# A macaron block on eight cores: another order of norm and adaptive scale in the first stage, and low parts of pieces on one engine

## The diff under test

The sum of squares is taken per token (a column for each token tile), its root inverted there, and a diagonal matrix spreads it again into a row for every partition; x is multiplied by it before the adaptive scale is known. All eight blocks of the first 16 columns of `mod` are summed by TensorE, in two halves of four blocks; two product steps stand between the blocks of the second half. VectorE alone makes the blocks, differences and all low parts of the sets; the scheme's signs change with the weight sums on GpSimd. Two gate additions stand among the sets. In the last part VectorE subtracts whole pieces. x is laid out in DRAM with the token half outside.

```diff
-SEQ = [(0, 0), (0, 1), (1, 0), (1, 1)] + [(r, j) for r in (0, 1) for j in range(2, 7)]
+SEQ = [(0, 0), (1, 0), (0, 1), (1, 1)] + [(r, j) for r in (0, 1) for j in range(2, 7)]
+ADA_ORDER = (0, 1, 4, 5, 2, 3, 6, 7)
...
+        ada_row_ps = [psG[0:1, 1, 1, 0:ADA_W], psU[0:1, 512:512 + ADA_W]]
+        sq0 = [psG[:, 0, 0, :], psG[:, 0, 1, :], psG[:, 1, 0, :]]
...
@@ SyncE @@
             sp.dma_start(par[:], a["par"]).then_inc(s_par, 16)
-            sp.dma_start(kst[:, 0:K_PERSIST], a["table"][:, 0:K_PERSIST]).then_inc(s_table, 16)
             for t in range(2):
                 for kh, block in enumerate(((x_b11, x_b12), (x_b21, x_b22))):
-                    sp.dma_start(block[t][:], a["x"][:, 4 * kh:4 * kh + 4, half(t)]).then_inc(s_x[t], 16)
-            for q in range(ADA_FIRST):
-                sp.dma_start(ada_start[q][:], a["w_ada"][q]).then_inc(s_ada[q], 16)
+                    sp.dma_start(block[t][:], a["x"][:, t, 4 * kh:4 * kh + 4]).then_inc(s_x[t], 16)
+                if t == 0:
+                    sp.dma_start(kst[:, 0:K_PERSIST], a["table"][:, 0:K_PERSIST]).then_inc(s_table, 16)
             load_pair(0)
+            for i in range(ADA_FIRST // 2):
+                load_ada_start(i)
             load_pair(1)
+            for i in range(ADA_FIRST // 2, ADA_FIRST):
+                load_ada_start(i)
...
@@ TensorE @@
+            def token_sum(t):
+                pe.wait_ge(s_acc, 8 * t + 8)
+                for c in range(4):
+                    at = 512 * t + P * c
+                    ins = mm(psS[:, 512 * t + c:512 * t + c + 1], acc0[:, at:at + P], ones[:, 0:1], start=True, stop=True)
+                ins.then_inc(s_ms, 1)
+
+            def rstd_row(t):
+                pe.wait_ge(s_rstd, t + 1)
+                mm(psS[:, half(t)], ones, flat(diag0[:]), start=True, stop=True).then_inc(s_row0, 1)
...
-            for t in range(2):
-                norm_sum(0, t)
-            for e in range(0, ADA_FIRST, 2):
-                ada_row_sum(e + 1)
-                ada_sum(e)
-                if e:
-                    ada_turn(e - 1)
-            ada_turn(ADA_FIRST - 1)
+            token_sum(0)
+            rstd_row(0)
+            token_sum(1)
+            for i in range(ADA_FIRST):
+                ada_row_sum(i)
+                if i == 0:
+                    rstd_row(1)
+                if i % 4:
+                    ada_turn(i - 1)
+                if i % 4 == 3:
+                    ada_turn(i)
+                if i in (4, 5):
+                    pair_step(i - 4, 0)
...
@@ product of pieces @@
                 pe.wait_ge(p_lo_dve, p + 1)
-                pe.wait_ge(p_lo_pool, p + 1)
...
@@ ScalarE @@
+            group_hi(0, 0)
+            ada_row_copy(0)
+            group_hi(0, 1)
+            ada_row_copy(1)
+            group_hi(0, 2)
+            ada_row_copy(2)
+            group_hi(0, 3)
+            ada_row_copy(3)
+            set_hi(0, "B11", x_b11, 4)
+            ada_row_copy(4)
+            set_hi(4, "Y1", y1, 4, scale1)
+            snapshot(0, 0)
+            ada_row_copy(5)
+            group_hi(1, 0)
+            ada_row_copy(6)
+            ada_row_copy(7)
+            set_hi(1, "B21", x_b21, 4)
+            set_hi(2, "T2", t2, 2)
+            set_hi(3, "T3", t3, 2)
+            snapshot(1, 0)
+            set_hi(5, "T4", t4, 2)
+            set_hi(6, "B22", x_b22, 2)
...
@@ VectorE @@
+            def ada_half(h):
+                dve.wait_ge(s_ada_mm, 4 * h + 4)
+                m, u, q = (x.rearrange("p (s d) -> p s d", s=2)[:, :, 4 * h:4 * h + 4] for x in (mod[:, 0:16], psU[:, 0:16], par[:, 0:16]))
+                v.tensor_tensor(m, u, q, ALU.add).then_inc(s_ada_done, 1)
+                dve.wait_ge(s_ada_done, h + 1)
+                v.scalar_tensor_tensor(scale1[:, 4 * h:4 * h + 4], ..., ALU.add, ALU.mult).then_inc(s_cols, 1)
+            def norm_x(t, kh):
+                dve.wait_ge(s_row0, t + 1)
+                for d in range(4 * kh, 4 * kh + 4):
+                    x = x_block(d, t)
+                    v.tensor_tensor(x, x, psS[:, half(t)], ALU.mult).then_inc(s_x0, 1)
+            def whole(x, kh, ready):
+                dve.wait_ge(s_x0, ready)
+                for k in range(4):
+                    d = 4 * kh + k
+                    v.tensor_scalar(x[:, k], x[:, k], scale1[:, d:d + 1], mod[:, SH1 + d:SH1 + d + 1], ALU.mult, ALU.add).then_inc(s_t, 1)
...
+                    if (t, d) == (1, 3):
+                        spread_rstd(0)
+            norm_x(0, 0)
+            spread_rstd(1)
+            norm_x(1, 0)
+            for k in range(4):
+                dve.wait_ge(s_x0, 5 + k)
+                v.tensor_tensor(y1[:, k], x_b12[:, k], x_b11[:, k], ALU.subtract).then_inc(s_t, 1)
+            norm_x(0, 1)
+            ada_half(0)
+            whole(x_b11, 0, 4)
+            set_lo(0, x_b11, 4)
+            norm_x(1, 1)
+            for k in range(4):
+                v.scalar_tensor_tensor(s_lo[4][:, k], y1[:, k], scale1[:, k:k + 1], s_hi[4][:, k].bitcast(F32), ALU.mult, ALU.subtract).then_inc(s_set_lo, 1)
+            ada_half(1)
+            whole(x_b21, 1, 12)
+            set_lo(1, x_b21, 4)
+            whole(x_b22, 1, 16)
+            for k in range(4):
+                v.scalar_tensor_tensor(t2[:, k], y1[:, k], scale1[:, k:k + 1], x_b22[:, k], ALU.mult, ALU.subtract).then_inc(s_t, 1)
+            gate0_add(0)
+            set_lo(2, t2)
+            for q in range(2):
+                both = slice(2 * q, 2 * q + 2)
+                v.tensor_tensor(t3[:, both], t2[:, both], x_b11[:, both], ALU.add).then_inc(s_t, 2)
+            gate0_add(1)
+            set_lo(3, t3)
+            for q in range(2):
+                both = slice(2 * q, 2 * q + 2)
+                v.tensor_tensor(t4[:, both], x_b21[:, both], t2[:, both], ALU.add).then_inc(s_t, 2)
+            set_lo(5, t4)
+            set_lo(6, x_b22)
...
             def piece(p):
                 dve.wait_ge(p_hi_done, p + 1)
-                w = width(p) * 5 // 8
+                w = width(p)
...
@@ GpSimd @@
-            for e in range(0, ADA_FIRST, 2):
-                pool.wait_ge(s_ada[e], 16)
-                src = ada_start[e][:, 4:8]
-                g.tensor_tensor(src, src, c_act[:, 4:8].unsqueeze(2).to_broadcast([P, 4, ADA_W]), ALU.mult).then_inc(s_ada_p, 1)
             weight_sums(0)
...
+            for gr in range(4):
+                group_lo(0, gr)
             weight_sums(1)
+            group_lo(1, 0)
...
-            def piece(p):
-                pool.wait_ge(p_hi_done, p + 1)
-                w = slice(width(p) * 5 // 8, width(p))
-                g.tensor_tensor(p_lo[p % RING][:, w], p_raw[p % RAW_RING][:, w], p_hi[p % RING][:, w].bitcast(F32),
-                                ALU.subtract).then_inc(p_lo_pool, 1)
```

More of the change, by code:

```diff
@@ L55 @@
 ADA_ALL = 9 * D // ADA_W
-ADA_ROWS = ADA_FIRST // 2
 ADA_PER = 2
@@ L78 @@
 ADDED = {s: i + 1 for i, s in enumerate([s for s in SEQ if s[1] in (1, 4, 5)])}
-GROUPS_FIRST = [(0, 0), (1, 0), (0, 1), (0, 2), (0, 3)]
+GROUPS_FIRST = [(0, 0), (0, 1), (0, 2), (0, 3), (1, 0)]
 GROUPS = GROUPS_FIRST + [(r + 1, GROUP[j]) for r, j in SEQ if j in GROUP_END and r + 1 < FT and (r, j) != (0, 1)]
 SPLIT = {x: i + 1 for i, x in enumerate(GROUPS)}
-T1_DONE, T2_DONE, T3_DONE, T4_DONE = 4, 8, 12, 16
+SET = {j: 4 * i for i, j in enumerate((0, 4, 1, 2, 3, 5, 6))}
+WHOLE = {name: 4 * i for i, name in enumerate(("Y1", "B11", "B21", "B22", "T2", "T3", "T4"))}
+ADA_ORDER = (0, 1, 4, 5, 2, 3, 6, 7)
 HALF = ROPE // 2
@@ L327, in kernel_program @@
         s_lo = [sb(f"set_lo{j}", 96 + 16 * j, [4, 512], F32R) for j in range(7)]
[L328 to L332, removed]
+        x_b11, x_b12 = sb("x_b11", 136, [4, 512]), sb("x_b12", 152, [4, 512])
+        x_b21, x_b22 = sb("x_b21", 168, [4, 512]), sb("x_b22", 192, [4, 512])
+        y1, t2, t3, t4 = (sb(n, kb, [4, 512]) for n, kb in (("y1", 80), ("t2", 184), ("t3", 144), ("t4", 176)))
+        acc0 = sb("acc0", 160, [T])
         ada = [sb(f"ada{j}", kb, [4, ADA_W]) for j, kb in enumerate((14, 18, 82))]
@@ L336, in kernel_program @@
         g1, up1, up0 = (sb(n, kb, [512]) for n, kb in (("g1", 76), ("up1", 78), ("up0", 80)))
-        ada_start = [sb(f"ada_start{j}", kb, [8, ADA_W]) for j, kb in enumerate((88, 96, 104, 112, 120, 128, 136, 160))]
-        ada_row = sb("ada_row", 66, [ADA_ROWS * ADA_W])[0:1]
+        ada_start = [sb(f"ada_start{j}", kb, [8, ADA_W]) for j, kb in enumerate((104, 112, 120, 128, 144, 176, 184, 104))]
+        ada_row = sb("ada_row", 66, [ADA_FIRST * ADA_W])[0:1]
+        diag0 = sb("diag0", 74, [4, P])
         SLOTS_R, SLOTS_L = (120, 128, 136, 148, 156, 164, 176, 184), tuple(range(24, 88, 8))
@@ L514, in kernel_program @@
             "side_hi_done", "side_lo_done", "side_used", "side_read"))
-        p_hi_done, p_lo_dve, p_lo_pool, p_used = (sem(n) for n in (
-            "piece_hi_done", "piece_lo_vector", "piece_lo_gpsimd", "piece_used"))
```

(113 more changed lines are left out.)

121 lines of the change are left out of this document (57 added, 64 removed).

## What the kernel has to compute

```python
mod = (silu(c) @ w_ada + b_ada).reshape(b, 9, D_MODEL)        # D_MODEL = 1024, SEQ = 1024
sh1, sc1, g1, sh2, sc2, g2, sh3, sc3, g3 = [mod[:, i] for i in range(9)]
h = rmsnorm(x, norm1_w) * (1 + sc1) + sh1
x = x + 0.5 * g1 * swiglu(h, ffn1_w_gu, ffn1_w_down)          # D_FF = 2816, float32
h = rmsnorm(x, norm2_w) * (1 + sc2) + sh2
x = x + g2 * hybrid_mixer(h, ...)                             # attention and SSD, gated
h = rmsnorm(x, norm3_w) * (1 + sc3) + sh3
x = x + 0.5 * g3 * swiglu(h, ffn2_w_gu, ffn2_w_down)
return rmsnorm(x, final_norm_w)
```

## Baseline

| | before |
|---|---|
| times, us | 1651.57, 1655.47, 1771.11 (median 1655.47) |
| profiled execution, us | 1648.82 |
| its span on the slowest core (6), us | 1647.0 |
| spans of the eight cores, us | 1637.2 to 1647.0 |
| mean granted TensorE clock | 0.962 to 0.967 |
| busy: TensorE / VectorE / ScalarE / GpSimd, us | 1488.3 / 895.9 / 615.7 / 782.7 |
| HBM read, MB | 191.81 |

### Profiler output for the unedited kernel

How to read it: one execution, slowest core, us unless ns; L and a number is a source line. 1 busy time by engine, 2 the same in 40 slices (tenths; PEclk the granted TensorE clock), 3 DMA queues, 4 the chain that set the end, 5 groups by cost and what they waited for, 6 DMA issues and landing times.

```text
span 1647.0 us, 17427 instructions; the slowest of 8 cores (1637.2 to 1647.0 us)
## 1 busy us (share of the span) xinstructions
PE 1488.3 (90%) x6780; PEld 1202.1 (73%) x6780; DVE 895.9 (54%) x999; ACT 615.7 (37%) x762; POOL 782.7 (48%) x373
## 2 busy tenths in 40 slices
PE   3639999999999799999899999999889989988897
PEld 1328888888887688887678888778777877766675
DVE  5863556665222564237843334455555555767775
ACT  4433333333333321124442233334333424455664
POOL 1776777776675433334442323133223322156696
PEclk9769999999999899999999999999999999989899
DMA  9205666665324733213211110322212211277693
GB/s 295 73 25 158 184 185 189 175 203 178 97 77 133 233 107 103 74 58 87 89 64 51 65 39 26 115 77 78 89 64 77 81 60 64 91 254 270 229 341 129
DMA packets 53537, 205.52 MB, mean 125 GB/s; under 512 B 5968, under 2 KB 7120, under 8 KB 45392
## 3 DMA queue, kind: packets, MB, share of 16 engines
q1 hardware_dynamic: 53456, 204.41, 39.0%
HBM read 191.81 MB, written 12.58 MB: 124 GB/s over the span
## 4 chain that ended last, share of the span: by engine, by line
PE 75%; DVE 10%; ACT 4%; issue 3%; DMA 2%; POOL 1%; ACTq 0%; SPq 0%; DVEq 0%
PE psG L768 11%; PE psG L770 11%; PE psG L769 11%; PE psG L849 8%; PE psG L850 8%; PE psG L851 8%; PE psS L754 3%; DVE act_t L1912 2%; PE psG L1133 2%; DMA hid_raw<-hid_keep 1%; PE psU L1028 1%; PE psU L956 1%; PE psG L1135 1%; PE psG L1134 1%; PE psU L994 1%
## 5 line engine op out<-in xcount | busy, mean ns | idle before, releaser
L2163 POOL TENSOR_TENSOR w_lo<-w_raw,w_hi 128x1024 fp32r<-128x1024 f32 (+1 forms) x68 | 155.8, 2291 | 469.2 <-ACT w_hi L1173 469.2
L849 PE MATMUL psG<-set_hi,w_l 128*128 128x512 f32 x616 | 245.3, 398 | 42.9 <-DVE g0a L1750 29.4
L768 PE MATMUL psG<-h_hi,w_lo 128*128 128x512 f32 x592 | 251.0, 424 | 3.6 <-POOL w_lo L2163 1.7
L2186 POOL TENSOR_TENSOR w_l<-w_x,w_h 128x1024 fp32r<-128x1024 f32 (+1 forms) x88 | 191.9, 2181 | 122.2 <-ACT w_h L1208 122.2
L850 PE MATMUL psG<-set_lo,w_h 128*128 128x512 f32 x616 | 241.5, 392 | 0.0
L851 PE MATMUL psG<-set_hi,w_h 128*128 128x512 f32 x616 | 241.2, 392 | 0.0
L770 PE MATMUL psG<-h_hi,w_hi 128*128 128x512 f32 x592 | 235.5, 398 | 0.0
L769 PE MATMUL psG<-h_lo,w_hi 128*128 128x512 f32 x592 | 235.5, 398 | 0.0
L2243 POOL TENSOR_TENSOR piece_lo<-piece_raw,piece_hi 128x768 fp32r<-128x768 f32 (+1 forms) x53 | 151.4, 2881 | 81.9 <-ACT piece_hi L1448 81.8
L849 PEld LDWEIGHTS psG<-set_hi,w_l 128*128 128x128 f32 x616 | 116.8, 190 | 69.6 <-issue 43.7
L1173 ACT ACTIVATE w_hi<-w_raw 128x1024 fp32r<-128x1024 f32 (+1 forms) x69 | 69.6, 1009 | 249.2 <-PE psG L770 236.8
(11 more groups left out here) (300 smaller groups left out, 2554.3 us busy)
## 6 DMA issues: line engine op xcount, KB each, us to landing
piece_raw<-in_w_pieces SPq DMA_DIRECT2D x51, 1024.0 KB, 7.2
ada<-in_w_ada SPq DMA_DIRECT2D x56, 512.0 KB, 6.6
w_x<-in_w_gu SPq DMA_DIRECT2D x44, 512.0 KB, 7.8
w_raw<-in_w_win SPq DMA_DIRECT2D x37, 512.0 KB, 3.6
side_raw<-in_w_side SPq DMA_DIRECT2D x24, 512.0 KB, 4.2
hid_raw<-hid_keep SPq DMA_DIRECT2D x22, 512.0 KB, 7.0
ada_start<-in_w_ada SPq DMA_DIRECT2D x8, 1024.0 KB, 24.4
w_raw<-in_w_dn SPq DMA_DIRECT2D x16, 512.0 KB, 5.2
```

The source lines that it names most:

```text
L768: mm(out_, w_lo[:, j, k, :], hk[:, half(t)], start=(k == 0), stop=False)
L849: mm(out_, wl[:, k], s_hi[j][:, k], start=first, stop=False, skip_group_check=not opens)
L2163: g.tensor_tensor(w_lo[:, n % 2, 0:kt], w_raw[:, n % 2, 0:kt], w_hi[:, n % 2, 0:kt].bitcast(F32), ALU.subtract).then_inc(w_lo_done, 1)
L2186: g.tensor_tensor(lo, src, hi.bitcast(F32), ALU.subtract).then_inc(s_glo, 1)
```

## Measured

New time over old: 0.9872, so faster.

| | before | after |
|---|---|---|
| median of the timed runs, us | 1653.52 | 1634.15 (1630.71 to 1636.24) |
| ratio to before | | 0.9872, 95% interval 0.9852 to 0.9893 |
| profiled execution / its span, us | 1648.82 / 1647.0 (core 6) | 1633.51 / 1631.7 (core 7) |
| spans of cores 0 to 3, us | 1639.6 to 1644.4 | 1618.4 to 1622.8 |
| spans of cores 4 to 7, us | 1637.2 to 1647.0 | 1622.1 to 1631.7 |

The kernel is about 19 us faster, 1.3%. GpSimd lost 187 us of work. VectorE is 22 us less busy, and that comes from the first stage (92.8 to 68.4 us of core 0's first 140 us), where four reductions of 3.7 us and four reciprocals of 1.7 us are gone. In some executions two or more cores show a lower granted clock and take longer, so where all timings of a kernel have such cores, marks on its other cores are compared.

The account below looks back on a forecast made before the run. VectorE's operand sets, with the first gate addition queued last, were taken to bound the first stage. 31 us less some 4 for a cold clock gave 27, plus 1 in the tail; from near 1652 to 1624 us, range 1612 to 1641.

Parts of the forecast that it names:

- What bounds the first stage: First gate/up product: VectorE's operand sets, with the first gate addition queued behind the last, leave TensorE idle 29.4 us.
- The first stage gives 27 us: First two weight tiles end near 110 instead of 141 us: 31 us off the path, 27 counted after cold-clock cost.
- The first half of the columns at 44 us: Scale columns, first half: row sums of about 3.6 us each on TensorE, starting from 25 us, done at 44 us.
- The second half 24 us later: Scale columns, second half: at about 68 us after the first at 44, with two product steps between the sums.
- VectorE's 25 us of work behind the columns: First stage: 12 operations of 512 columns at about 0.66 us, 12 of 1024 at twice that, two gate additions; ending near 93 us.
- TensorE follows VectorE closely to the end of the first weight tile: First stage: TensorE ends tile 0 near 96 us, after VectorE near 93, and tile 1 five steps later, near 110.
- The allowance of 4 us for a cold TensorE clock: First stage: a cold TensorE clock between the row sums may cost some 4 us.
- The last part gives 1 us: Tail: VectorE's piece grows from 2.02 us to about 2.4 but no longer waits for GpSimd's 2.88; 1 us gained.
- The other side, 1660 us: VectorE at 3.2 us a piece limits a tail of 53 pieces, first stage gains only 10 us; no separate chance given.
- Everything after moves forward whole: Behind the first stage: everything waits on TensorE, so the 27 us counted there carry through in full.

## Looking back

### Why the time fell in the forecast's range, but by other sums

The kernel fell from 1653.5 to 1634.2 us, 19 us, where 28 were forecast: 27 from the first stage and 1 from the last part. The runs show 11 us from the first stage and 8 us from the last part. So one error offset part of the other, and the range (1612 to 1641 us) was wide: the miss of the first stage alone would have put the time at 1640 us, just inside it.

**What bounds the first stage: right.** Before, TensorE idled 29.4 us because its next bank was freed by an addition at the end of VectorE's queue. After, that addition stands among the sets and the wait for it is 1.6 to 2.4 us.

**The first stage gives 27 us: missed, it gave 11.** The last gate/up matmul starts at 524.5 us instead of 535.5, and with only this stage changed at 524.0 us. The forecast had four marks in this stage, and core 7 shows where each interval went wrong:

| mark | forecast, us | core 7, us | lost in this interval, us |
|---|---|---|---|
| first half of the scale's columns | 44 | 50.5 | 6.5 |
| second half of the columns | 68 | 78.8 | 4.3 |
| VectorE ends the operand sets | 93 | 105.1 | 1.3 |
| TensorE ends the first two weight tiles (14 steps) | 110 | 131.6 | 9.5 |

- *The first half of the columns at 44 us: it came at 50.5 us (median of the cores 48.7).* I let the first row sum start at 25 us. It stood in TensorE's queue behind the sum of squares of the second token half, which waited for VectorE until 28.6 us, started at 30.4 us and took 6.3 us instead of 3.6. No run changed this, so its share of the shortfall is read from the marks alone, some 5 us.
- *The second half 24 us later, with two product steps between the sums: it came 28.3 us later.* I counted each step at its 2.8 us. The second one's weight group was not there (ScalarE made it behind a copy of the sums' row, GpSimd behind that; TensorE waited 3.3 us), the step took 4.5 us, most of it at half clock, and all of it stood in front of the sums that VectorE waited for, idle for 17 us. With the step moved behind the sums 20.4 us pass between the halves and the gate/up product ends 9 us earlier. This is the larger part of the shortfall.
- *VectorE's 25 us of work behind the columns: nearly right, 26.3 us.*
- *TensorE follows VectorE closely to the end of the first weight tile: it did not.* I summed VectorE's queue and left out ScalarE's. On core 7 the fifth step of the tile waited 5.7 us for a copy behind a table load, two gates and a weight group, and the clock was at half speed after it. Moving that copy alone gave 3 us, since the waits partly moved to the next copy. With both copies moved as well as the product step, GpSimd's weight groups ended the waits, and 0.8 us more was gained than with the step alone.

The two repairs together gave 10 of the 16 us that were missing; the late first half of the columns accounts for about 5 more by its mark.

**The allowance of 4 us for a cold TensorE clock: it cost about 6 on core 7.** The first row sum took 6.3 us instead of 3.6, the step between the sums 4.5 instead of 2.7, and the step behind the 5.7 us wait 4.5 instead of 2.7: 6 us in three places for which others waited. TensorE had been idle or had waited shortly before each. That is a sum of durations; no run took the clock out. The granted clock from 80 to 110 us was 0.73 on that core.

**The last part gives 1 us: missed, it gave 8.** I priced a whole piece on VectorE well (2.4 us against 2.29) and saw that it had room in the second feed-forward. I did not ask what GpSimd's work cost VectorE's other operations. With only the pieces changed the stretch from the first piece to the second feed-forward took 93.6 instead of 102.3 us; with only the first stage changed it stayed at 102.4; with idle subtractions of 768 columns on GpSimd, for which nobody waits, it took 106.9. In this stretch VectorE's turns, sums and scalings stand in a chain between products, and beside GpSimd a scaling of 256 columns took 2.07 us instead of 0.42. Its start and end say why: it began while a GpSimd subtraction ran and ended 0.28 us after that one. Each of the 36 VectorE subtractions of 1280 columns on core 0 that began while one of GpSimd ran ended 1.35 us after it, where a free one takes 1.49 us. In the chain of work that ended last on core 0 four such operations, `y_skip`, `act_t`, `xo` and `merged`, shrank by 1.6, 1.4, 0.9 and 0.7 us, 4.6 of the 8 us; the rest isn't itemised. That the product of a piece no longer waits for GpSimd's 3.1 us has a small share: on core 0 TensorE waited 8.3 us for GpSimd's low parts in this stretch before, and waits 7.1 us for VectorE's after, about 1 us less.

The Trainium skill says, on the page "SBUF — State Buffer", section "Who interferes with whom", that a VectorE instruction with two SBUF inputs contends with a GpSimd instruction that reads SBUF, and one with at most one SBUF input outside the two-port modes doesn't. The trace agrees: `y_skip`, `diag` and `xo` with two SBUF inputs fell by 0.9 to 1.65 us, `turned`, which reads PSUM and SBUF, stayed at 1.22 us, and `hidT_lo`, which does too, took 0.42 us beside GpSimd.

**The other side, 1660 us: did not come.** It asked for VectorE at 3.2 us a piece, a rate read from pieces that had GpSimd beside them; without it a piece takes 2.29 us. With idle subtractions on GpSimd a piece took 2.8 to 3.0 us and VectorE was 95% busy in the second feed-forward, and still the cores at a clock of 0.950 to 0.962 had a median span of 1648.5 us, 2 us above those of the kernel before. Its lowest time, 1663.8 us, came from two cores at 0.941.

**Everything after moves forward whole: nearly.** The 11 us of the first stage are still there 900 us later (first pieces at 1414.2 instead of 1425.0 us). In the second feed-forward some cores give back 4 us: at a granted clock of 0.81 instead of 0.96 core 7 took 75.5 us from its first feed-forward piece to the down product, before 71.4, while core 0 took 71.0 us at 0.89. The metric is the slowest core, so it gained less than the first four cores did (spans 21 us lower by their medians). Why the clock was lower isn't settled; with only the first stage changed, one core had 0.97 and another 0.79 there. At a clock like the one before (0.97) the same part took 67.7 us, on core 4 of the kernel with one copy moved, against 71.4 us with only the first stage changed: on that core the change of the pieces gains 3.7 us more, which the lower clock hid on others.

**In one sentence:** the kernel gained 8 us, most of it because VectorE's operations no longer wait for GpSimd's in the last part, and 11 us in the first stage, where a product step put in front of the adaptive sums, with copies stuck in ScalarE's queue, kept away 10 more and the late start of the sums some 5.

### What to carry to other kernels

Work placed in an idle slot of an in-order engine is free only if its own inputs are ready and nobody waits for what stands behind it; look at both before counting it as hidden (here a step of 2.8 us cost 7.8). When the engine that bounded a stage gets shorter, write down the queues of the other engines for the same stage, since a copy, a table load or a weight split takes over. And price moving work off GpSimd by the VectorE operations that run beside it, not only by the work moved: with only the pieces changed GpSimd lost 152 us of work (782.7 to 630.7) and VectorE, which took it over, was 4 us busier (895.9 to 900.2).

### What the runs showed of the hardware that was not expected

- The granted TensorE clock in the last 100 us differs between cores of one run by 0.79 against 0.97 with the same instructions. From the first piece of the second feed-forward to the down product the changed kernel took 75.5 us at 0.81 and 71.0 us at 0.89, TensorE being busy nearly all the time; the changed kernel with one ScalarE copy moved took 67.7 us at 0.97 (one core).
- The profile put the waits for ScalarE's copies down to "issue": 5.7 us before the fifth step of the first tile on five cores, and 7.3 us on the other three. The copy's place in the queue and its end (107.2 us) showed the true releaser, and moving it moved the wait.
